# Reordering the normalisation steps of an mLSTM chunk loop across loop turns

**Profile.** One profiled execution on the slowest core, in us unless ns is written; L12 is line 12 of the kernel. 1 busy time (PEld: TensorE's weight loads), 2 busy tenths in 40 slices (PEclk: granted clock), 3 DMA queues, 4 the chain that ended last, 5 costly groups with the idle time before them and its releaser, 6 DMA issues.

```text
span 2599.7 us, 26845 instructions; the slowest of 8 cores (2582.8 to 2599.7 us)
## 1 busy us (share of the span) xinstructions
PE 1506.4 (58%) x7913; PEld 748.1 (29%) x7913; DVE 987.3 (38%) x2206; ACT 708.4 (27%) x1744; POOL 56.7 (2%) x77
## 2 busy tenths in 40 slices
PE   1358762363362534621869555377877777887873
PEld 1124320232131321410434444233333333333321
DVE  3211213433434434341333442026545445454545
ACT  2201025333243331530042332104222222222214
POOL 0000000000000000000000001201000000000000
PEclk9879985665665755555969667587999989898986
DMA  8200000000100101007160006836020110201003
GB/s 191 61 17 7 2 1 0 1 18 1 34 1 2 33 1 34 1 2 202 20 111 1 1 1 106 141 46 100 1 39 13 28 24 11 40 1 27 1 1 138
DMA packets 67044, 94.69 MB, mean 36 GB/s; under 512 B 4826, under 2 KB 47484, under 8 KB 66903
## 3 DMA queue, kind: packets, MB, share of 16 engines
q0 software_dynamic: 42000, 49.17, 12.6%
q1 hardware_dynamic: 24903, 43.81, 5.2%
HBM read 125.10 MB, written 17.03 MB: 55 GB/s over the span
## 4 chain that ended last, share of the span: by engine, by line
PE 40%; DVE 20%; ACT 15%; issue 12%; DMA 10%; DVEq 1%; SPq 1%; ACTq 1%; POOL 0%; POOLq 0%
PE pst L316 37%; ACT big L338 11%; DVE big L361 9%; DVE big L341 8%; ACT big L365 4%; PE pst L320 2%; DMA big<-xp 2%; DMA big<-w_out 2%; DVE big L352 1%; DMA big<-cv 1%; DMA big<-bconv 1%; DMA big<-ck 1%; DVEq L183 1%; ACT L338 1%; DMA big<-fconv0T 1%
## 5 line engine op out<-in xcount | busy, mean ns | idle before, releaser
L316 PE MATMUL pst<-big 128*128 128x512 bf16 (+6 forms) x6892 | 1379.9, 352 | 805.8 <-DVE big L341 294.4
L316 PEld LDWEIGHTS pst<-big 128*128 128x128 bf16 (+2 forms) x6892 | 648.5, 109 | 1532.3 <-issue 1116.8
L338 ACT ACTIVATE big<-big 128x1 f32<-128x1 f32 (+6 forms) x591 | 264.6, 454 | 639.0 <-DVE big L361 196.4
L341 DVE TENSOR_TENSOR big<-big,pst 128x512 f32<-128x512 f32 (+2 forms) x382 | 241.6, 662 | 370.4 <-PE pst L316 325.8
L365 ACT ACTIVATE big<-pst 128x128 bf16<-128x128 f32 (+7 forms) x445 | 198.9, 451 | 409.7 <-PE pst L316 279.5
L338 ACT ACTIVATE big<-pst,big 128x512 f32<-128x512 f32 (+3 forms) x276 | 151.6, 554 | 500.2 <-PE pst L316 463.8
L320 PE MATMUL pst<-big 128*128 128x128 bf16 (+2 forms) x1021 | 133.6, 298 | 250.4 <-DVE big L352 107.5
L361 DVE SCALAR_TENSOR_TENSOR big<-big 128x512 f32<-128x512 f32 (+5 forms) x397 | 234.7, 596 | 106.7 <-ACT big L365 68.9
L341 DVE TENSOR_TENSOR big<-big 128x128 bf16<-128x128 f32 (+6 forms) x345 | 127.6, 372 | 299.0 <-ACT big L338 292.7
L320 PEld LDWEIGHTS pst<-big 128*128 128x128 bf16 (+2 forms) x1021 | 101.3, 141 | 281.5 <-issue 279.6
L341 DVE TENSOR_TENSOR big<-pst,big 128x128 bf16<-128x128 f32 (+3 forms) x143 | 96.9, 678 | 85.8 <-ACT big L338 79.9
(11 more groups left out here) (28 smaller groups left out, 175.0 us busy)
## 6 DMA issues: line engine op xcount, KB each, us to landing
big<-xp SPq DMA_DIRECT2D x32, 512.0 KB, 8.6
big<-f_wup POOLq DMA_DIRECT2D x10, 1024.0 KB, 15.9
big<-ck POOLq DMA_DIRECT2D x16, 512.0 KB, 5.9
big<-cv POOLq DMA_DIRECT2D x16, 512.0 KB, 8.3
y_p<-big SPq DMA_DIRECT2D x16, 512.0 KB, 2.7
big<-f_wdown POOLq DMA_DIRECT2D x10, 512.0 KB, 17.9
C_s<-big SPq DMA_DIRECT2D x4, 1024.0 KB, 5.1
big<-w_in POOLq DMA_DIRECT2D x3, 1024.0 KB, 41.5
```

The source lines that it names most:

```text
L316: k.op("pe", lambda e: e.matmul(out.ap, lhsT.ap, rhs.ap, start=start, stop=stop), reads=lhsT.bufs + rhs.bufs, writes=out.bufs)
L338: k.op("act", lambda e: e.activation(out.ap, in_.ap, func, **kw), reads=rd, writes=wr)
L341: k.op(eng, lambda e: e.tensor_tensor(out.ap, a.ap, b.ap, op), reads=a.bufs + b.bufs, writes=out.bufs)
```

**Timings so far.**

- time, median of 2 runs: 2599.42 us (2598.01 to 2600.82)
- profiled execution, its own time: 2601.22 us
- span of its slowest core: 2599.7 us (cores: 2582.8 to 2599.7)
- mean granted TensorE clock, by core: 0.750 to 0.758
- TensorE matmul busy: 1506.4 us, 58%
- VectorE busy: 987.3 us, 38%
- ScalarE busy: 708.4 us, 27%

**Reference program.**

```python
def _mlstm_chunk(carry, inp):
    C0, n0, m0 = carry
    ...
    s = jnp.einsum('bhtd,bhsd->bhts', q, k) * Dm
    num = jnp.einsum('bhts,bhsv->bhtv', s, v) + inter[..., None] * jnp.einsum('bhvk,bhtk->bhtv', C0, q)
    den = jnp.sum(s, axis=-1) + inter * jnp.einsum('bhk,bhtk->bht', n0, q)
    h = num / jnp.maximum(jnp.abs(den), jnp.exp(-m))[..., None]
    ...
    C1 = cdec[..., None, None] * C0 + jnp.einsum('bhs,bhsv,bhsk->bhvk', wdec, v, k)
    ...

def headnorm(h, g):
    return h * lax.rsqrt(jnp.mean(h * h, axis=-1, keepdims=True) + EPS) * g.astype(jnp.float32)
...
    ha = headnorm(jnp.transpose(ha, (0, 2, 1, 3)), w['a_hnorm']).reshape(B, L, D_A)
    ha = jax.nn.sigmoid(a_o) * ha.astype(x.dtype)
```

**Change tried.** The combination into `num` leaves `stage1` and becomes `stage1b`; `stage2` is cut in three parts, "a" (denominator and reciprocal), "b" (Square, Ln, Exp) and "c" (scaled output). One turn of the loop now issues `stage1(t)`, "a" of tile t-1, `stage1b(t)`, "b" of tile t-1 and "c" of tile t-2, and the loop has one more turn. The operations and their operands are the same.

```diff
+        pJs = [None] * NCR
+
         def stage1(t_):
...
             pI = V(psb(5, 129), PB(5))
             mm(pI, V(SDs[r], B("SD", r)), vx)
-            cp("act", V(intras[r], B("intra", r)), pI)
-            stt("dve", V(nums[r], B("num", r)), pJ, V(cols[:, t_, 4 + h:5 + h], B("cols")), V(intras[r], B("intra", r)), ALU.mult, ALU.add)
+            pJs[r] = pJ
...
-        def stage2(t_):
+        def stage1b(t_):
+            r = t_ % NCR
+            pI = V(psb(5, 129), PB(5))
+            cp("act", V(intras[r], B("intra", r)), pI)
+            stt("dve", V(nums[r], B("num", r)), pJs[r], V(cols[:, t_, 4 + h:5 + h], B("cols")), V(intras[r], B("intra", r)), ALU.mult, ALU.add)
+
+        def stage2(t_, part):
...
+            if part == "a":
+                tt("dve", V(hsm[:, 0:1], hb(0)), V(num[:, 128:129], Bn), V(cols[:, t_, 12 + h:13 + h], B("cols")), ALU.max)
+                stt("dve", V(hsm[:, 1:2], hb(1)), V(num[:, 128:129], Bn), -1.0, V(hsm[:, 0:1], hb(0)), ALU.mult, ALU.max)
+                k.op("dve", lambda e: e.reciprocal(hsm[:, 2:3], hsm[:, 1:2]), reads=[hb(1)], writes=[hb(2)])
+                return
+            if part == "b":
+                act(V(junk, B("Et", 0)), V(num[:, 0:128], Bn), AF.Square, scale=V(hsm[:, 2:3], hb(2)), accum=V(hsm[:, 3:4], hb(3)))
+                act(V(hsm[:, 4:5], hb(4)), V(hsm[:, 3:4], hb(3)), AF.Ln, scale=1.0 / HD, bias=EPS)
+                act(V(hsm[:, 5:6], hb(5)), V(hsm[:, 4:5], hb(4)), AF.Exp, scale=-0.5)
+                return
+            if part == "c":
+                tt("dve", V(hsm[:, 6:7], hb(6)), V(hsm[:, 5:6], hb(5)), V(hsm[:, 2:3], hb(2)), ALU.mult)
+                stt("dve", V(sgo[:, t_, :], B("sgo", t_)), V(num[:, 0:128], Bn), V(hsm[:, 6:7], hb(6)), V(sgo[:, t_, :], B("sgo", t_)), ALU.mult, ALU.mult)
+                return
...
-        for t_ in range(NT + 1):
+        for t_ in range(NT + 2):
             if t_ < NT:
                 stage1(t_)
-            if t_ >= 1:
-                stage2(t_ - 1)
+            if 1 <= t_ <= NT:
+                stage2(t_ - 1, "a")
+            if t_ < NT:
+                stage1b(t_)
+            if 1 <= t_ <= NT:
+                stage2(t_ - 1, "b")
+            if t_ >= 2:
+                stage2(t_ - 2, "c")
```

**Predicted.** The prediction took a ring through VectorE, TensorE and ScalarE to bound the chunk loop. Saving 16 x 2.03 = 32.5 us a head, 130 over four heads, gave 2599 - 130 = 2470 us, range 2452 to 2492.

**Effect.** New time over old: 0.9503, so faster.

| | before | after |
|---|---|---|
| median time | 2601.55 us (10 runs, 2595.05 to 2665.48) | 2475.29 us (11 runs, 2465.68 to 2514.86) |
| ratio, undisturbed runs | | 0.9503, 95% interval 0.9469 to 0.9538 |
| profiled execution, its own time | 2601.22 us | 2479.62 us |
| span of its slowest core | 2599.7 us (core 5) | 2478.1 us (core 1) |
| spans of all cores | 2582.8 to 2599.7 us | 2452.4 to 2478.1 us |

The medians take in a few executions that fell in a slower state of the chip, the ratio does not. It stands for 2601.55 x (1 - 0.9503) = 129.3 us; the interval reaches from 120 to 138 us.

What follows compares the result with a forecast made beforehand.

Steps and rivals of the forecast that it cites:

- A ring bounds the loop, not an engine: In the chunk loop no engine is full; work circles VectorE, TensorE and ScalarE, with a period of 4.12 us.
- Both waits go, each by its own half of the change: VectorE's 0.78 us wait takes the three small steps; scaling another chunk late finds its Exp, waited for 1.35 us, done.
- The period becomes 1.29 + 0.27 + 0.53 = 2.09 us: One chunk's turn of the loop, 4.12 us before, loses the 2.03 us from first small step to small product.
- What remains is nearly all VectorE issuing back to back: In the chunk loop, the remaining 2.09 us a turn was to be nearly all VectorE starting instructions without idling.
- ScalarE doesn't become the bound: In the chunk loop, ScalarE's copies and about 1.1 us for square to Exp end before its next copy is ready.
- Running side by side stretches the instructions: In the chunk loop VectorE and ScalarE double each other's instruction lengths: period 4.18 us, about 2603 us; given little.
- 32.5 us a head, 130 in all, and the whole reaches the end: 16 x 2.03 us saved in each head's loop, four heads one after another, all of it off the kernel's time.
- the tail: The part behind chunk 16 of each head, expected to save about as much again as one 2.03 us period.

**Why the prediction was right.**

The main cause: in every turn of the chunk loop VectorE waited twice for ScalarE, 1.35 us for the Exp and 0.78 us for the copied product. The new order puts work of neighbouring chunks into both waits, so a turn takes 2.07 us where it took 4.12. The loops of the four heads together shrink from 281.7 to 153.1 us on the same core, by 128.5 us, and the kernel from 2601.55 to 2475.29 us (ratio 0.9503, interval 0.9469 to 0.9538).

- *A ring bounds the loop, not an engine* (each chunk goes from VectorE over TensorE and ScalarE back to VectorE, then to ScalarE and back once more). Right. VectorE was busy 41% of eight turns before and TensorE 18%. The Trainium skill ("Perfetto Trace Analysis", Identifying the Most-Contended Engine) says to work first on the engine with the highest occupancy, and that for TensorE matmul busy time is not a good measure of how near it is to its limit. By busy time over the whole span that would be TensorE, 58% against VectorE's 38%, and the gain didn't come from there; within the loop the rule points to VectorE, and it was VectorE's gaps that held the time.
- *Both waits go, each by its own half of the change.* Right, and tested. With only the scaling moved a turn later the period was 2.74 us and the kernel took 2518.0 us; VectorE still waited 0.81 us for the product. With only the small steps moved ahead it was 3.03 us and 2536.5 us, with 0.86 us of waiting for the Exp left. Neither half alone gives 2.07.
- *The period becomes 1.29 + 0.27 + 0.53 = 2.09 us* (masked scores to combination, to the small product, to the next masked scores). Measured 2.07, term by term 1.28 + 0.27 + 0.52.
- *What remains is nearly all VectorE issuing back to back.* Half right. The combination is still released by ScalarE's copy, 0.14 us behind the reciprocal's end; VectorE is 78% busy. Two more small steps on VectorE, 0.33 us of its order, lengthened the turn by 0.20 us and the loops by 12.2 us (the kernel took 2487.6 us): 0.13 us was free. The prediction took the wait for the product as filled "almost exactly" by the three small steps, when 0.13 us of it stayed.
- *ScalarE doesn't become the bound.* Right: its busy time in eight turns is 11.12 of 16.58 us, and each turn it idles 3.5 / 8 = 0.44 us ahead of the copy of the state.
- *Running side by side stretches the instructions* (the way to about 2603 us). It did not happen: Square has 401 ns before and after, the combination 353 and 353. The Trainium skill ("Vector Engine (DVE) Microarchitecture Reference", Measured stream behaviour on trn2) states that VectorE and ScalarE, measured side by side on separate tiles, each keep their full rate; this trace agrees.
- *32.5 us a head, 130 in all, and the whole reaches the end.* Measured 32.1 a head and 128.5 in all, and 129.3 by the ratio. That the total is so close is in part luck. It was counted as fifteen periods of 2.03 us and one more for the tail, for which no row was given. Between a head's first fifteen reciprocals there are fourteen intervals; they shrank by 29.4 us, 2.10 each, where the count gives 28.4. The last two intervals, the turn with the sample tokens and the one behind it, shrank by 2.7 us together, where the count leaves 4.1. The two misses nearly cancel. Nothing was given back behind the loops that stands out from scatter: the part behind them is 7 us shorter on one core and 19 us longer on another. Where that scatter comes from was not tried.

The predicted 2470 us lies 5 us below the median. Of that, 1.5 us is the size of the loops' gain and about 2.5 the starting time, which was taken as 2599 and has a median of 2601.55 over ten runs; the rest is within what runs of one kernel differ by.

**What to carry to other kernels.**

When no engine is full in a loop, write one turn as a sum of start distances on the engine that is visited most, and look for the idle brackets in it. Work of a neighbouring turn that needs nothing new, put into them, can save about their sum: here 2.05 us of a turn, with idle brackets of 1.35 and 0.74. Reckon overlapping halves of such a change together, since here the later scaling alone saved 86.7 us of the loops, the earlier small steps alone 65.8, and both 128.5. A slot filled to the last tenth of a microsecond is a new limit close by: the next 0.33 us of work put there cost 0.20.

**What the runs showed of the hardware.**

VectorE's one-column steps in this loop are paced by what they read, not by their length. A step that reads the result of the step ahead of it starts 0.26 us behind it (872.64 and 872.90, both steps 0.16 us long); with the scaling moved alone, a step that doesn't read the reciprocal ahead of it started 0.08 us behind (903.02 and 903.10). It isn't the kind of operation: with two more steps in front, three equal ones stand in a row, and the second, which reads the first, starts 0.26 us behind it, the third, which reads neither, 0.08 us behind the second (880.57, 880.82 and 880.90). A dependence within the engine, with the wait that the kernel puts in for it, so cost about 0.18 us a step; no run has the dependence without the wait.

The Trainium skill ("VectorE: DVE Perf Modes", The DRAIN you can't avoid) states that the next operation does not start until the pipe is empty, that one which is not held starts earlier, and that in a chain of eight copies a semaphore behind each cost nothing extra. The start 0.08 us behind, ahead of the reciprocal's end, fits the second of these; the copies' result does not carry over to these short steps, where the dependent step with its semaphore waits longer.
